# A new product order for the joint Strassen chunks, with the shared product copied by ScalarE into the next sums' bank

## The diff under test

The bank B is no longer summed with the help of t1. ScalarE copies P1 from A into B (SEED), and P6 accumulates on that copy; ScalarE also copies P6+P1 out of B to u2 before P7 accumulates, and P7's sum to u3 before P4 accumulates. VectorE keeps four operations of a unit instead of seven: H1 (hidden rows of half one), C12, H2 (half two) and C22 (u3 plus P5). ScalarE has five instead of three. TensorE's order in unit w becomes P1, P4 of w-1, P3 of w-1, P6, P2, P7, P5. P6 has no start flag any more, so in the first two units of a series one matmul P0 writes the bank B before ScalarE's copy. For the same reason the down projection runs all of its pieces with 364 columns (the last had 360, and its hidden columns 360 to 363 are set to zero once in a series), and it rotates over three banks instead of four.

```diff
 # numbering: what a product waits for, and its bank
         def unit(w):
             first = w == W0[f]
+            if w < W0[f] + 2:
+                product(w, "P0", None, B)
+                self.seed_need[w] = (self.pe_grp, len(self.gneed))
+            else:
+                self.seed_need[w] = self.bank_last[B]
             product(w, "P1", None, A)
-            product(w, "P6", None, B)
             if not first:
                 late(w - 1, "P4")
-            product(w, "P2", (self.a_w, self.aw[(w, "T1")]), A)
-            if not first:
                 late(w - 1, "P3")
-            product(w, "P7", (self.d_w, self.dw[(w, "U2")]), B)
+            product(w, "P6", (self.a_w, self.aw[(w, "SEED")]), B)
+            product(w, "P2", (self.a_w, self.aw[(w, "SEED")]), A)
+            product(w, "P7", (self.a_w, self.aw[(w, "U2")]), B)
             product(w, "P5", None, C)
-            self.bank_last[A] = (self.a_w, self.aw[(w, "C11")])
+            self.bank_last[A] = (self.a_w, self.aw[(w, "SG")])
...
             if nm == "P4":
-                product(w, "P4", (self.d_w, self.dw[(w, "U3")]), B)
+                product(w, "P4", (self.a_w, self.aw[(w, "U3")]), B)
...
-            free = (A, B, self.banks(w)[0], C)
+            free = (B, C, A) if w == W0[f] + 12 * len(JC[f]) - 1 else (A, B, C)
             for i, (h, m, p) in enumerate(JDOWN):
-                group(("down", f, c, h, m, p), self.d_x, add(f, c, h, m, p), free[i % 4])
+                group(("down", f, c, h, m, p), self.d_x, add(f, c, h, m, p), free[i % 3])
...
 # TensorE, pe_unit
+        if w < W0[f] + 2:
+            self.pe_product(w, "P0")
         self.pe_product(w, "P1")
+        if not first:
+            self.pe_product(w - 1, "P4")
+            self.pe_product(w - 1, "P3")
         if p == 0:
             T.wait_ge(self.p_s, 4 * (w // 3) + 4)
         self.pe_product(w, "P6")
-        if not first:
-            self.pe_product(w - 1, "P4")
         self.pe_product(w, "P2")
-        if not first:
-            self.pe_product(w - 1, "P3")
         self.pe_product(w, "P7")
         self.pe_product(w, "P5")
...
 # ScalarE, act_series
             A.wait_ge(self.pe_grp, self.done("P1", w))
+            A.wait_ge(*self.seed_need[w])
+            A.activation(self.bank(self.g[("P6", w)])[:, 0:psz], self.bank(self.g[("P1", w)])[:, 0:psz], AF.Copy).then_inc(self.a_w, 1)
+            A.wait_ge(self.pe_grp, self.done("P6", w))
             if w >= 2:
-                A.wait_ge(self.d_w, self.dw[(w - 2, "C21")])
-            A.activation(self.t1[i][:, 0:psz], self.bank(self.g[("P1", w)])[:, 0:psz], AF.Copy).then_inc(self.a_w, 1)
...
+                A.wait_ge(self.d_w, self.dw[(w - 2, "C12")])
+            A.activation(self.u2[i][:, 0:psz], self.bank(self.g[("P6", w)])[:, 0:psz], AF.Copy).then_inc(self.a_w, 1)
             if w > W0[f]:
                 self.act_gate2(w - 1)
+            self.act_gate1(w)
+            A.wait_ge(self.pe_grp, self.done("P7", w))
+            if w >= 2:
+                A.wait_ge(self.d_w, self.dw[(w - 2, "H2")])
+            A.activation(self.u3[i][:, 0:psz], self.bank(self.g[("P7", w)])[:, 0:psz], AF.Copy).then_inc(self.a_w, 1)
...
 # VectorE, dve_series, dve_unit, dve_up2
-                    self.dve_unit(w)
+                    if w > W0[f]:
+                        self.dve_unit(w - 1)
+                    self.dve_up2(w)
...
         V.wait_ge(self.pe_grp, self.done("P4", w))
-        V.tensor_tensor(b4, b4, t1, ALU.add).then_inc(self.d_w, 1)
-        V.wait_ge(self.d_w, self.dw[(w, "C21")])
-        V.wait_ge(self.a_w, self.aw[(w, "C11")])
+        V.wait_ge(self.a_w, self.aw[(w, "SG")])
         V.tensor_tensor(self.hidj[:, j, p, 0, 0:psz], b4, sg, ALU.mult).then_inc(self.d_w, 1)
         V.wait_ge(self.pe_grp, self.done("P3", w))
-        V.wait_ge(self.d_w, self.dw[(w, "U2")])
+        V.wait_ge(self.a_w, self.aw[(w, "U2")])
         V.tensor_tensor(b3, b3, u2, ALU.add).then_inc(self.d_w, 1)
```

More of the change, by code:

```diff
@@ L138, in _sbuf @@
         self.rstd = at("sb_rstd", [128, HC], F32, offset=stage + 8 * HC)
-        self.t1, self.u2, self.u3, self.sg = (
+        self.u2, self.u3, self.sg = (
             [at("sb_%s_%d" % (nm, i), [128, JW], F32, offset=stage + 4 * 368 * (2 * k + i)) for i in range(2)]
-            for k, nm in enumerate(("t1", "u2", "u3", "sg")))
+            for k, nm in enumerate(("u2", "u3", "sg")))
         self.ssum = at("sb_ssum", [128, HC], F32R, offset=self._off(self.rstd))
@@ L292, in _sems @@
         self.d_w = s("d_w")
+        self.d_pad = s("d_pad")
         self.d_T = s("d_T")
@@ L502, in chunk_end @@
         def chunk_end(f, c, w):
-            late(w, "P4")
-            late(w, "P3")
+            for nm in ("P4", "P3"):
+                late(w, nm)
             joint_down(f, c, w)
@@ L605, in _number @@
                 ffn(1, c, h)
-        self.dw, self.aw = {}, {}
+        self.dw, self.aw, self.seed_need = {}, {}, {}
         for w, (f, c, j, p) in enumerate(UNITS):
-            for nm, d in (("U2", 0), ("C21", 1), ("H1", 1), ("C12", 1), ("U3", 0), ("C22", 0), ("H2", 1)):
+            for nm, d in (("H1", 1), ("C12", 1), ("H2", 1), ("C22", 0)):
                 if not d or w > W0[f]:
                     self.dw[(w - d, nm)] = len(self.dw) + 1
-            for nm, d in (("T1", 0), ("C11", 0), ("S2", 1)):
+            for nm, d in (("SEED", 0), ("U2", 0), ("S2", 1), ("SG", 0), ("U3", 0)):
                 if not d or w > W0[f]:
@@ L614, in _number @@
             if w + 1 == W0[f] + 12 * len(JC[f]):
-                for nm in ("C21", "H1", "C12", "H2"):
+                for nm in ("H1", "C12", "H2"):
                     self.dw[(w, nm)] = len(self.dw) + 1
@@ L1218, in pe_product @@
         x, t = self.xnh, self.T
-        lhs, rhs = {"P1": (a[:, 0], x[:, 0, 0:4]), "P2": (a[:, 1], x[:, 0, 4:8]), "P3": (s[:, 3], x[:, 1, 4:8]),
+        lhs, rhs = {"P0": (a[:, 0], x[:, 0, 0:4]), "P1": (a[:, 0], x[:, 0, 0:4]), "P2": (a[:, 1], x[:, 0, 4:8]), "P3": (s[:, 3], x[:, 1, 4:8]),
                     "P4": (a[:, 3], t[:, 3]), "P5": (s[:, 0], t[:, 0]), "P6": (s[:, 1], t[:, 1]),
@@ L1223, in pe_product @@
         self.open(g)
-        for k in range(4):
-            mm = T.matmul(self.bank(g)[:, 0:psz], lhs[:, k, :], rhs[:, k, p0:p0 + psz],
-                          start=(nm in ("P1", "P6", "P5") and k == 0), stop=(k == 3), skip_group_check=True)
+        for k in range(1 if nm == "P0" else 4):
+            mm = T.matmul(self.bank(g)[:, 0:JW if nm == "P0" else psz], lhs[:, k, :], rhs[:, k, p0:p0 + (JW if nm == "P0" else psz)],
+                          start=(nm in ("P0", "P1", "P5") and k == 0), stop=(k == 3), skip_group_check=True)
         mm.then_inc(self.pe_grp, 1)
@@ L1236, in pe_joint_down @@
         w = UNITS.index((f, c, 3, 0))
+        T.wait_ge(self.d_pad, f - 1)
         for h, m, p in JDOWN:
-            psz = JP[p][1]
             if (h, m) == (0, 0):
@@ L1243, in pe_joint_down @@
             for kk in range(4):
-                mm = T.matmul(self.bank(g)[:, 0:psz], wv[kk // 2][:, kk % 2, m * 128:(m + 1) * 128],
-                              self.hidj[:, kk, p, h, 0:psz], start=(kk == 0), stop=(kk == 3))
+                mm = T.matmul(self.bank(g)[:, 0:JW], wv[kk // 2][:, kk % 2, m * 128:(m + 1) * 128],
+                              self.hidj[:, kk, p, h, 0:JW], start=(kk == 0), stop=(kk == 3))
             mm.then_inc(self.pe_grp, 1)
@@ L1601, in act_series, with act_gate1 @@
             A.wait_ge(self.pe_grp, self.done("P1", w))
+            A.wait_ge(*self.seed_need[w])
+            A.activation(self.bank(self.g[("P6", w)])[:, 0:psz], self.bank(self.g[("P1", w)])[:, 0:psz], AF.Copy).then_inc(self.a_w, 1)
+            A.wait_ge(self.pe_grp, self.done("P6", w))
             if w >= 2:
-                A.wait_ge(self.d_w, self.dw[(w - 2, "C21")])
-            A.activation(self.t1[i][:, 0:psz], self.bank(self.g[("P1", w)])[:, 0:psz], AF.Copy).then_inc(self.a_w, 1)
[L1605 to L1608, removed]
+                A.wait_ge(self.d_w, self.dw[(w - 2, "C12")])
+            A.activation(self.u2[i][:, 0:psz], self.bank(self.g[("P6", w)])[:, 0:psz], AF.Copy).then_inc(self.a_w, 1)
             if w > W0[f]:
                 self.act_gate2(w - 1)
+            self.act_gate1(w)
[3 more added lines that the diff above has]
+            A.activation(self.u3[i][:, 0:psz], self.bank(self.g[("P7", w)])[:, 0:psz], AF.Copy).then_inc(self.a_w, 1)
+    def act_gate1(self, w):
+        A = self.nc.scalar
+        psz = JP[w % 3][1]
+        A.wait_ge(self.pe_grp, self.done("P2", w))
+        if w >= 2:
+            A.wait_ge(self.d_w, self.dw[(w - 2, "H1")])
+        A.activation(self.sg[w % 2][:, 0:psz], self.bank(self.g[("P2", w)])[:, 0:psz], AF.Silu).then_inc(self.a_w, 1)
     def act_gate2(self, w):
@@ L2068, in dve_series @@
         w = W0[f]
+        V.memset(self.hidj[:, :, 2, :, JP[2][1]:JW], 0.0).then_inc(self.d_pad, 1)
         for c in JC[f]:
@@ L2079, in dve_unit @@
```

(20 more changed lines are left out.)

## What the kernel has to compute

```python
D_MODEL = 1024
D_FF = 4 * D_MODEL
def _ffn_half(x, g, w_gu, w_down):
    h = _rmsnorm(x, g)
    gate, up = jnp.split(h @ w_gu, 2, axis=-1)
    return (jax.nn.silu(gate) * up) @ w_down
...
x = x + 0.5 * _ffn_half(x, norm_g[i, 0], ffn_w_gate_up[i, 0], ffn_w_down[i, 0])
```

## The kernel as it stood

| what | number |
|---|---|
| median of 3 runs | 3197.75 us |
| the profiled execution, its slowest core | 3195.5 us |
| cores | 3193.6 to 3195.5 us |
| granted TensorE clock, mean | 0.999 on every core |
| PE busy | 3162.2 us, 99% of the span |
| DVE busy | 2325.7 us, 73% |
| ACT busy | 814.9 us, 26% |
| PE share of the chain that ended last | 94% |
| share of that chain of the joint products (L1225) | 19% |
| share of that chain of the joint down projection (L1244) | 11% |
| one joint down add of VectorE (L2134) | 535 ns, x576 |
| one ScalarE copy or SiLU of 364 columns (L1604, L1608) | 473 ns, x144 each |

### One profiled run, no edit

How to read it: one execution, slowest core, us unless ns; L and a number is a source line. 1 busy time by engine, 2 the same in 40 slices (tenths; PEclk the granted TensorE clock), 3 DMA queues, 4 the chain that set the end, 5 groups by cost and what they waited for, 6 DMA issues and landing times.

```text
span 3195.5 us, 64985 instructions; the slowest of 8 cores (3193.6 to 3195.5 us)
## 1 busy us (share of the span) xinstructions
PE 3162.2 (99%) x20956; PEld 2009.2 (63%) x20956; DVE 2325.7 (73%) x4943; ACT 814.9 (26%) x1538; POOL 776.9 (24%) x763
## 2 busy tenths in 40 slices
PE   8999999999999999999999999999999999999998
PEld 6666666666666666666666666666666666666665
DVE  7777677765677756687768888885767578888865
ACT  4222322233222223221222222221311222222216
POOL 0001310003200014455433222212321232222214
PEclk9999999999999999999999999999999999999999
DMA  8865787765587753545543222222454442222235
GB/s 184 159 96 94 120 149 127 124 104 100 91 149 124 117 84 56 83 74 87 82 71 49 41 41 39 39 39 46 74 79 69 73 64 38 40 39 38 38 54 146
DMA packets 186678, 265.30 MB, mean 83 GB/s; under 512 B 96368, under 2 KB 132848, under 8 KB 186352
## 3 DMA queue, kind: packets, MB, share of 16 engines
q0 software_dynamic: 52272, 189.32, 40.2%
q1 hardware_dynamic: 132448, 69.58, 8.8%
q10 hardware_dynamic: 1632, 2.23, 0.3%
HBM read 422.42 MB, written 30.06 MB: 142 GB/s over the span
## 4 chain that ended last, share of the span: by engine, by line
PE 94%; DVE 2%; POOL 1%; issue 1%; ACT 1%; DMA 1%; SPq 0%; DVEq 0%; ACTq 0%; POOLq 0%
PE ps L1107 39%; PE ps L1225 19%; PE ps L1336 14%; PE ps L1244 11%; PE ps L1174 4%; PE ps L1156 3%; PE ps L1481 2%; POOL sb_rstd L994 1%; DVE sb_xnh L1938 1%; DMA sb_x<-xT 1%; PE ps L1425 0%; PE ps L1299 0%; PE ps L1438 0%; PE ps L1402 0%; DVE sb_x L1983 0%
## 5 line engine op out<-in xcount | busy, mean ns | idle before, releaser
L1107 PE MATMUL ps<-sb_xnh,sb_wh 128*128 128x408 f16 (+1 forms) x6736 | 1049.5, 315 | 1.2 <-DVE sb_hid L2062 0.7
L1107 PEld LDWEIGHTS ps<-sb_xnh,sb_wh 128*128 128x128 f16 x6736 | 652.8, 98 | 365.2 <-issue 6.0
L1973 DVE TENSOR_TENSOR sb_hid<-ps,sb_tmp 128x408 bf16<-128x408 f32 (+1 forms) x424 | 222.5, 528 | 438.3 <-PE ps L1107 308.2
L930 POOL DMA_DIRECT2D sb_wh<-wpc x207 | 113.7, 549 | 1713.2 <-PE ps L1107 739.1
L1983 DVE SCALAR_TENSOR_TENSOR sb_x<-ps,sb_x 128x408 f32<-128x408 f32 (+1 forms) x960 | 467.7, 530 | 61.0 <-PE ps L1336 29.6
L1336 PE MATMUL ps<-sb_hid,sb_wbf 128*128 128x408 bf16 (+1 forms) x3072 | 478.6, 317 | 5.6 <-DVE sb_x L1983 5.4
L1707 ACT ACTIVATE sb_tmp<-ps 128x408 f32<-128x408 f32 (+1 forms) x424 | 194.9, 467 | 964.3 <-PE ps L1107 952.7
L1336 PEld LDWEIGHTS ps<-sb_hid,sb_wbf 128*128 128x128 bf16 x3072 | 299.4, 98 | 179.4 <-issue 10.0
L1244 PE MATMUL ps<-sb_hidj,sb_wbf 128*128 128x364 bf16 (+1 forms) x2304 | 356.2, 317 | 1.1 <-DVE sb_x L2134 1.1
L2134 DVE SCALAR_TENSOR_TENSOR sb_x<-ps,sb_x 128x364 f32<-128x364 f32 (+1 forms) x576 | 304.6, 535 | 43.9 <-DVE sb_x L2134 4.1
L1225 PE MATMUL ps<-sb_T,sb_sum 128*128 128x364 f16 (+1 forms) x1728 | 312.5, 317 | 0.0
(11 more groups left out here) (247 smaller groups left out, 3328.2 us busy)
## 6 DMA issues: line engine op xcount, KB each, us to landing
sb_wh<-wpc POOLq DMA_DIRECT2D x207, 512.0 KB, 6.8
sb_wbf<-wpc POOLq DMA_DIRECT2D x150, 512.0 KB, 8.6
sb_cs<-w_cs SPq DMA_DIRECT2D x20, 408.0 KB, 6.3
sb_x<-xT SPq DMA_DIRECT2D x8, 544.0 KB, 15.3
w_xs<-sb_xn SPq DMA_DIRECT2D x16, 272.0 KB, 6.9
sb_U<-w_xs SPq DMA_DIRECT2D x128, 34.0 KB, 4.1
sb_xn<-w_ys SPq DMA_DIRECT2D x128, 34.0 KB, 6.3
yT<-sb_x SPq DMA_DIRECT2D x8, 544.0 KB, 2.7
```

Of the source, the lines that this page charges most:

```text
L930: G.dma_start(out=dst[p % NWBF][:, :], in_=self.d_wpc[self.piece_src[p]]).then_inc(self.ld_w[p % NWBF], 16)
L1107: mm = T.matmul(self.bank(g)[:, 0:nsz], w[:, k, :], xn[:, h, k, n0:n0 + nsz], start=(k == 0), stop=(k == KT - 1))
L1973: V.tensor_tensor(self.hid[:, j, n0:n0 + nsz], self.bank(self.g[("up", f, c, h, j, n)])[:, 0:nsz], self.tmp[u % 4][:, 0:nsz], ALU.mult).th ...
```

## Timing with the edit

Run time went up by 1.8%.

The changed kernel takes 3249.17 us (median of 4 runs) against 3197.47 us before: a ratio of 1.0183, with a 95% interval of 1.0161 to 1.0204. It is slower, by about 52 us or 1.6% as the medians stand; whether by more than 2% the ratio alone leaves open, for its interval reaches 1.0204. The profiled execution is the one of 3274.48 us, in which cores 0 and 1 had a mean granted clock of 0.88 in their first 100 us and 0.82 in the next, against 1.00 on core 2; it counts in the ratio, while runs more than 1.5% above the fastest of their kernel are left out of every ratio here. The other three took 3248.39 to 3249.81 us.

A forecast was written before the change was run, and what follows sets the result against it. TensorE was taken to bound the kernel. A 0.30 us stall in 144 units gives 43 us, with the extra columns 45 us; 3197.75 + 45 = 3243 us, range 3226 to 3262.

The forecast's parts named there:

- The main cause: P7 overwrites P6's bank with only P2 between and must wait for ScalarE's copy of P6: 43 us for 144 units.
- The size of the stall: P7's wait for the copy of P6: 0.30 us a unit, from 0.26 in the opening unit and 0.33 with 0.93 us spacing.
- The other new links: Seed copy, copy of P7 before P4, sum before P3: 0.2 to 0.3 us to spare, so they should not add.
- The change saves nothing on the path: Three adds fewer for VectorE and two copies more for ScalarE are worth nothing by themselves; no product is saved.
- The small terms: Extra columns in the down projection, about 1.3 us in all, and the four P0 matmuls, about 0.6 us.
- the widened down projection: Wider third piece adds 4 columns to each of 64 matmuls in each of 12 chunks, about 1.3 us in all.
- The P0 term: The four added P0 matmuls cost about 0.6 us.

## Afterwards

### Why the prediction was right in its cause, and where its terms were off

**The main cause: one link between two products of a bank, with one product to hide it behind.** The changed kernel took 3249.17 us against 3197.47 before. In the new order P7 adds into the bank that P6 has just filled, and ScalarE must copy that bank out between the two. From P6's first matmul to P7's this takes 0.93 us (P6 itself, until ScalarE starts) + 0.47 us (the copy of 364 columns) + 0.15 us (until TensorE's next matmul) = 1.55 us. Only P2 stands between, so without the wait P7 would start after 1.23 us. TensorE stands still for 0.32 us a unit (0.26 to 0.60), 46.1 us in 144 units, out of the 50.2 us by which the two stretches of these units (the series) grew. With the copy reading an SBUF tile of the same width and P7 no longer waiting for it, and all else of the change kept, the kernel took 3202.37 us against 3196.97 us before. With the copy halved (0.32 us instead of 0.47) it took 3226.45 us, and the stall fell by the same 0.15 us a unit. The forecast named this link. It took its length from the first unit of a series before the change, where P2 had to wait for the copy of P1 with only P6 between, and that held.

**The size of the stall: 0.30 us forecast, 0.32 measured.** The forecast took the middle between the opening unit, where ScalarE's read began 0.87 us after the product (0.26 us lost), and the steady spacing of 0.93 us (0.33 us lost by its account; 0.93 + 0.47 + 0.15 - 1.23 is 0.32). The steady one was the right one to take: 0.32 us in 144 units is the 46.1 us measured, against 43 forecast. The trace before held this number outright, in the unit that opens the second series (P1, P6, ScalarE's copy, P2):

```profile
2603.54 0.78 PE L1225 MATMUL ps<-sb_xnh,sb_wh 128*128 128x364 f16 x4
...
2604.15 0.78 PE L1225 MATMUL ps<-sb_T,sb_sum 128*128 128x364 f16 x4
...
2604.47 0.47 ACT L1604 ACTIVATE sb_t<-ps 128x364 f32<-128x364 f32 x1 [15.89 <-PE ps L1225]
...
2605.09 0.78 PE L1225 MATMUL ps<-sb_xnh,sb_wh 128*128 128x364 f16 x4 [0.15 <-ACT sb_t L1604]
```

The copy began 0.93 us after P1 and P2 1.55 us after it, 0.32 us late. The difference between 0.87 and 0.93 us goes with the kernel's code: only in the first two units of all does ScalarE pass one wait ahead of this copy, and from the third on there is a second one (`if w >= 2`). In both kernels exactly these two units show 0.87 to 0.88 us, and the records of the two waits start 0.055 us apart elsewhere. No run took the second wait out.

**The other new links have room: right in the steady units.** The forecast gave the seed copy, the copy of P7 and the sum before P3 0.2 to 0.3 us to spare. In the steady units of the changed kernel the trace shows 0.32, 0.30 and 0.21 us, and the steps ahead of P6, P4 and P3 are the plain 0.61 to 0.62 us. (Where the forecast said that two or three products stood between the products of a bank before, it left out P5 and P3, with four between; in the new order they have two.) How little room there is shows when P5 and P7 change places: then two products stand between P6 and P7 but only P1 between P7 and P4, the gap behind P2 vanishes, 0.32 us appear ahead of P4, and the kernel is as slow as before the swap (3248.83 us).

**The change saves nothing on the path: right.** On core 2, from the start of the first series to the end of the second, VectorE's busy time fell from 1098 to 883 us and ScalarE's rose from 300 to 408 us. The relief of VectorE gained nothing: with P7's wait for the copy taken out and VectorE's work as in the changed kernel, the time was still 5.4 us above before. The windows of that stretch, before (1399 us) and after (1449 us), with the columns PE, PEld, DVE, ACT and POOL busy, clock, DMA share and GB/s:

```profile
1694.00:3093.00 1399.00, 1393.09 (x9052) 883.95 (x9051) 1098.49 (x2122) 299.61 (x591) 352.45 (x340) 1.00 0.32 49
```

```profile
1694.00:3143.00 1449.00, 1418.75 (x9052) 873.46 (x9053) 882.84 (x1691) 408.31 (x879) 352.21 (x340) 1.00 0.29 48
```

**The small terms: undersized.** Beyond the stall the forecast had 1.9 us: 1.3 for the widened down projection and 0.6 for the P0 matmuls. The P0 term holds. The down projections grew by 2.8 us and not 1.3, though. The other 1.5 us come from the three banks in place of four, as the trace shows. Nine times in the changed kernel a VectorE add that began 0.36 us later than usual held TensorE up by 0.14 us, where before nine such adds held up nothing, and in the last down projection of each series the fourth group, in place of the fifth, waits for the first add, 0.14 us longer. The opening of a series, left out of the forecast, costs 1.0 us net for both series, for P6 has nothing but P1 before it and waits for the seed copy. So the forecast of 45 us, against 50.2 us in the series and about 52 us by the medians, fell short by 3 us in the stall, 1.5 us in the banks and 1.0 us in the openings, less 0.5 us by which P5 follows P7 sooner. The three misses lie on the same side: the forecast did not come close by errors that cancel. The 1.5 us or so between the series and the medians stays unexplained.

**Reading busy time.** Over those windows PE is busy for 99.6% before and 97.9% after: idle time rises by 24 us where 50 were lost, for each stall's first 0.16 us is counted as the matmul before. The Trainium skill, "Perfetto Trace Analysis", section "Identifying the Most-Contended Engine", says that TensorE's matmul busy share is not a good measure of the distance to the roofline, and to use MFU (the matmul work done against what the peak rate allows) and the weight loads' share instead. The trace agrees as far as the share of matmul time goes: with as many matmuls in a stretch 3.6% longer it fell by 1.7%. The weight loads' share falls from 883.95 of 1399 us to 873.46 of 1449, 63.2% to 60.3%, which is 4.6% of it and nearer to the loss, if above it.

### What to carry to other kernels

When TensorE is full, price a reordering by its links: the time from a product's first matmul to the reader's start, the reader's duration and the hop back (here 0.93 + 0.47 + 0.15 us) against the products that stand between (0.615 us each beside the first's own), so that here two between are enough and one is not. Look in the old trace for every spot that already has the new geometry, such as the opening of each series, for it shows the stall before anything is built, and check that the reader passes the same waits there as in the steady part. Check the result by the distances between matmul starts, since waits and busy shares hide up to the overlap of two matmuls, 0.16 us a time.

### What the runs showed that was not expected

- A stall can be all but invisible in the waits: 24.6 us in 144 units appeared as 0.6 us in 2.
- ScalarE's copy takes 473 ns for 364 columns and 323 ns for 182, both from PSUM to SBUF: 0.82 ns a column and 0.17 us fixed. The same 364 columns read from SBUF took 506 ns. So halving the columns of a copy on a link takes a third off it, not half.
- A shorter ring of banks costs little in the mean and shows only where a reader is late: with four banks nine late adds held up no matmul, with three each of nine held TensorE up by 0.14 us.
